# A hybrid decoder layer on eight cores: own-token products in plain fp32 column groups, raw rows turned, u and v rows fetched together three at a time, and memory values left unmade

## The chip, the cores and the metric

The kernel runs on all 8 cores of one Trainium2 chip (TRN2). Each core computes the output of 32 of the 256 tokens ("own" tokens); there is no exchange between the cores, so each of them computes the keys and values of all 256 tokens for itself. The metric is the device time in microseconds of the slowest core, from the first to the last instruction of the program, as the median of several runs. In the profile the engines are PE (TensorE matmul), PEld (its weight load), DVE (VectorE), ACT (ScalarE), POOL (GpSimd) and SP (SyncE, which here only issues DMAs).

## The reference, cut to what matters

```python
h_n = rmsnorm(h, norm_mix_g)                     # x is 256 x 1024, fp32 throughout
proj = h_n @ w_in                                # 1024 x 3072: q,k,v of group A, then q,k,v of group B
o_a = dilated_window_attention(rope(rmsnorm(q_a)), rope(rmsnorm(k_a)), v_a)      # 8 heads of 64
o_b = stick_breaking_attention(q_b, k_b, v_b)                                    # 8 heads of 64
h = h + concat(rmsnorm(o_a), rmsnorm(o_b)) @ w_out

h_n, mem_n = rmsnorm(h, norm_mem_g), rmsnorm(mem, norm_memtok_g)                 # mem is 256 x 1024
k, v = split(mem_n @ w_kv)                       # 4 heads of 128
p = softmax(rmsnorm(h_n @ w_q) @ rmsnorm(k).T * 128 ** -0.5)
h = h + (p @ v) @ w_o

q = rmsnorm(h, norm_ffn_g) @ w_q_peer            # PEER: 8 heads, 2 x 128 sub-keys each
top16 of 128 for both halves, top16 of the pair sums -> 16 experts a head, 128 a token
h = h + sum over experts of softmax(score) * gelu(x_n . u[expert]) * v[expert]   # u, v: 16384 x 1024
```

## The kernel before, in words

**Weights.** The weight matrices are cut into 16 units of 512 columns (K_B, Q_B, K_A, Q_A, V_B, V_A, K_MEM, OUT0, OUT1, V_MEM, Q_MEM, O_MEM, PEER0 to PEER3), each unit into two halves `a` of 128 x 2048 fp32 (1 MB). The list `ORDER` sets the sequence in which SP loads the 32 halves (L355) into a ring of 6 places; place n is loaded again once the semaphore `w_used` says that PE has finished half n-6. The list is written by hand, and so is the order of all work on every engine: nothing is scheduled by a program.

**Two kinds of product.** TensorE multiplies in a faster 32-bit form (fp32r). To keep fp32 accuracy each operand is split into a high part and a low part: ACT makes the high part of a weight half (`w_hi`, L810), then POOL (L406) or DVE (L1074) makes the low part in place (`ring_lo`). 30 of the 32 halves are split, 18 low parts by POOL and 12 by DVE. (1) *Row products* (L444, L464) make keys and values of all 256 tokens, as hi x hi + hi x lo + lo x hi, with 128-column stationary blocks of the normalised, turned input: K_B, K_A, V_B, V_A, K_MEM and V_MEM. (2) *Own-token products* (L476, in `project_own`) are for the 32 own tokens: the stationary block holds their high and low part side by side, 64 columns wide, and the moving operand is 512 columns of `w_hi`, then of `ring_lo`, so 8 matmuls a half; the two 32-row parts of the result are added by the matmul that turns it (L499, L495). O_MEM does the same at L700. Only PEER3 is done in plain fp32 (L489), which the profile records as two matmuls each, as all plain fp32 matmuls.

**The chain.** x is normalised by DVE (L1122), turned by PE (L518), split. Then keys and queries of B and A, values, the two attentions (DVE normalises K_A and Q_A in `norm_and_turn`, L1174 to L1192), the output projection, the memory attention (queries Q_MEM; scores L675; softmax; turn L681; product with the values `v_mem`, L688; O_MEM L700), then the PEER queries, key scores (L730) and the choice of experts in two halves of 16 (`choose`, L1330 to L1378, on DVE). Between the steps stand hand-placed waits; the row products of V_B, V_A, K_MEM and V_MEM are put into the gaps.

**Gathers.** POOL fetches for each of 32 expert columns j 128 rows of u and 128 rows of v (one for each partition; 4 KB each, 0.5 MB a gather) by indirect DMA (L423), 64 gathers in the order of the list `GATHERS`, into 20 places: 8 beside the ring, 12 in it once all weights are used. A place is free for a gather when DVE has taken the dot of its u, or PE its v. DVE takes the dots with the token (L1423), ACT the gelu in groups of four (L1025), DVE writes the weights into `spread` (L1433), PE multiplies them with the v rows (L759). The first group of four comes before the second `choose`, the rest behind it.

```python
for m, w in enumerate((hi_of(n), lo_of(n))):
    ins = pe.matmul(ps[0:PARTS, b, :], own[:, 4 * a + k].rearrange("p w t -> p (w t)"), w[:, k, :],
                    start=(first and k == 0 and m == 0), stop=(last and k == 3 and m == 1))
```

## Time and profile before

| | |
|---|---|
| time, median of 3 runs (range) | 325.75 us (322.33 to 327.69) |
| span of the profiled execution, slowest core (core 1) | 321.0 us |
| spans of the 8 cores in it | 308.9 to 321.0 us |
| cores 0 to 3, median span, granted clock | 318.2 us, 0.879 |
| cores 4 to 7, median span, granted clock | 310.3 us, 0.874 |
| busy: PE / PEld / DVE / ACT / POOL | 231.1 / 142.5 / 199.0 / 109.3 / 162.7 us |
| bytes moved by DMA | 72.40 MB, mean 226 GB/s |

The profile is of one execution and gives its span alone; the median of the timed runs is 4.75 us above that span. In what follows, times within the execution are us from the span's start on core 1. A busy PE isn't PE at its peak: matmuls overlap, so the cost of one is read from the distance between starts.

### The profile page before, as it was taken

What the parts mean: (1) busy time and instruction counts of PE and PEld (TensorE: products, weight loads), DVE (VectorE), ACT (ScalarE), POOL (GpSimd) and SP (SyncE); (2) the same over time, 40 slices, a digit from 0 to 9 for tenths busy, and PEclk for the clock granted to TensorE, in tenths of its full rate; (3) what the DMA queues carried; (4) which work ended last, traced back from release to release, by engine and by line L of the source; (5) the groups of instructions that cost most, each with busy time, mean ns of one, the idle gap of its engine ahead of it and who ended that gap; (6) DMA issues with size and microseconds to landing.
All of it is one profiled execution on the core that took longest, in us unless ns stands there. A gap on an engine that the chain in (4) does not pass through costs nothing.

```text
span 321.0 us, 2817 instructions; the slowest of 8 cores (308.9 to 321.0 us)
## 1 busy us (share of the span) xinstructions
PE 231.1 (72%) x950; PEld 142.5 (44%) x950; DVE 199.0 (62%) x446; ACT 109.3 (34%) x180; POOL 162.7 (51%) x96
## 2 busy tenths in 40 slices
PE   5199998997029779968949999576401996555666
PEld 5199776675028667654847673171000221110111
DVE  0386958989993824798963558463398954333432
ACT  2476679392053544526632442141002000000000
POOL 2055508529555419391653256577105777778100
PEclk9769999999657979995975999957955899999999
DMA  6899997836600308995630684999933999999970
GB/s 114 247 338 320 344 338 259 251 132 200 176 0 2 131 5 270 304 300 201 231 132 0 247 277 129 297 329 328 330 159 112 280 311 328 320 323 326 330 274 29
DMA packets 15550, 72.40 MB, mean 226 GB/s; under 512 B 1904, under 2 KB 2160, under 8 KB 11312
## 3 DMA queue, kind: packets, MB, share of 16 engines
q1 hardware_dynamic: 6032, 38.61, 37.6%
q0 software_dynamic: 9216, 33.56, 32.0%
q10 hardware_dynamic: 288, 0.07, 0.2%
q8 instruction: 7, 0.11, 0.1%
q14 instruction: 7, 0.06, 0.1%
HBM read 72.09 MB, written 0.13 MB: 225 GB/s over the span
## 4 chain that ended last, share of the span: by engine, by line
DVE 36%; PE 24%; DMA 14%; POOL 8%; ACT 6%; issue 5%; another core or an unknown queue 4%; SPq 3%; POOLq 0%; DVEq 0%; ACTq 0%
DMA room<-weights 8%; POOL room L423 8%; PE ps L759 7%; PE ps L444 6%; DMA room<-v_rows,expert_i 6%; DVE ring_lo L1074 5%; PE ps L476 4%; ACT w_hi L810 3%; DVE stage L1187 3%; DVE room L1423 3%; DVE junk L1374 2%; SPq L355 2%; DVE turned L1273 2%; DVE stage L1180 2%
## 5 line engine op out<-in xcount | busy, mean ns | idle before, releaser
L406 POOL TENSOR_TENSOR ring_lo<-room,w_hi 128x2048 fp32r<-128x2048 f32 x18 | 87.9, 4888 | 86.3 <-ACT w_hi L810 71.0
L759 PE MATMUL ps<-room,k_memt 128*32 128x512 f32 x128 | 60.8, 619 | 41.4 <-DVE k_memt L1433 18.9
L1423 DVE SCALAR_TENSOR_TENSOR room<-room,mem_rows 128x1024 f32<-128x1024 f32 x32 | 38.6, 1233 | 32.1 <-DMA room<-u_rows,expert_i 19.9
L810 ACT ACTIVATE w_hi<-room 128x2048 fp32r<-128x2048 f32 x29 | 55.1, 1909 | 9.7 <-DMA room<-weights 8.7
L759 PEld LDWEIGHTS ps<-room,k_memt 128*32 128x32 f32 x128 | 13.3, 113 | 88.3 <-issue 68.5
L423 POOL DMA_INDIRECT room<-u_rows,expert_i x32 | 33.0, 1032 | 28.2 <-DVE room L1423 17.6
L1074 DVE TENSOR_TENSOR ring_lo<-room,w_hi 128x2048 fp32r<-128x2048 f32 x12 | 35.9, 3002 | 13.0 <-ACT w_hi L810 13.0
L423 POOL DMA_INDIRECT room<-v_rows,expert_i x32 | 34.6, 1080 | 8.6 <-issue 8.1
L476 PE MATMUL ps<-w_hi,own 128*64 128x512 f32 x64 | 27.0, 422 | 3.9 <-DVE own L1095 3.8
L1025 ACT ACTIVATE acts<-dots 128x4 f32<-128x4 f32 (+1 forms) x9 | 1.8, 205 | 72.8 <-issue 48.8
L476 PE MATMUL ps<-ring_lo,own 128*64 128x512 f32 x64 | 26.6, 415 | 0.0
L444 PE MATMUL ps<-w_hi,x_hi 128*128 128x512 f32 x48 | 20.2, 420 | 2.7 <-POOL ring_lo L406 2.1
L444 PE MATMUL ps<-ring_lo,x_hi 128*128 128x512 f32 x48 | 19.4, 404 | 0.0
L444 PE MATMUL ps<-w_hi,x_lo 128*128 128x512 f32 x48 | 19.2, 401 | 0.0
L476 PEld LDWEIGHTS ps<-w_hi,own 128*64 128x64 f32 x64 | 9.1, 143 | 11.6 <-DVE own L1095 4.2
L444 PE MATMUL ps<-w_hi,m_hi 128*128 128x512 f32 x32 | 13.7, 428 | 0.0
L444 PE MATMUL ps<-ring_lo,m_hi 128*128 128x512 f32 x32 | 12.9, 403 | 0.0
L444 PE MATMUL ps<-w_hi,m_lo 128*128 128x512 f32 x32 | 12.8, 400 | 0.0
L1047 DVE TENSOR_SCALAR shifted<-mean_of 128x1 f32<-128x1 f32 (+4 forms) x7 | 1.1, 162 | 17.8 <-ACT root_of L777 17.7
L476 PEld LDWEIGHTS ps<-ring_lo,own 128*64 128x64 f32 x64 | 9.2, 144 | 5.9 <-issue 1.0
L444 PEld LDWEIGHTS ps<-w_hi,x_hi 128*128 128x128 f32 x48 | 9.4, 196 | 5.5 <-issue 3.6
L525 PE MATMUL ps<-ident 128*128 128x128 f32 x50 | 10.3, 381 | 1.6 <-POOL ident L391 1.6
(221 smaller groups left out, 379.4 us busy)
## 6 DMA issues: line engine op xcount, KB each, us to landing
room<-weights SPq DMA_DIRECT2D x32, 1024.0 KB, 8.8
x_rows<-x SPq DMA_DIRECT2D x2, 512.0 KB, 8.7
mem_rows<-mem SPq DMA_DIRECT2D x1, 1024.0 KB, 23.6
stage<-keys SPq DMA_DIRECT2D x1, 1024.0 KB, 8.6
const<-consts SPq DMA_DIRECT2D x1, 619.0 KB, 12.6
x_rows<-x SPq DMA_DIRECT2D x4, 128.0 KB, 7.4
gain_row<-ffn_gain_row SPq DMA_DIRECT2D x1, 512.0 KB, 7.7
room<-u_rows,expert_i POOLq DMA_INDIRECT x32
```

Of the source, the lines that this page charges most:

```text
L355: sp.dma_start(ring[n % WSLOTS], weights[n]).then_inc(w_loaded[n % WSLOTS], 16)
L406: pool.tensor_tensor(lo_of(n), raw_of(n), hi_of(n).bitcast(F32), ALU.subtract).then_inc(pool_lo_ready, 1)
L423: pool.indirect_dma_start(out=gathered[n % GSLOTS], out_offset=None, in_=(u_rows if table == "u" else v_rows), in_offset=bass.IndirectOffs ...
L444: ins = pe.matmul(bank(b + t), x_[:, 4 * a + k, t * P:(t + 1) * P], w[:, k, :], start=(a == 0 and k == 0 and m == 0), stop=(a == 1 and k = ...
L476: ins = pe.matmul(ps[0:PARTS, b, :], own[:, 4 * a + k].rearrange("p w t -> p (w t)"), w[:, k, :], start=(first and k == 0 and m == 0), sto ...
L525: pe.matmul(ps[:, b, 0:P], ident[:], ident[:], start=True, stop=True)
L759: ins = pe.matmul(ps[0:OWN, 5 + i, :], spread[:, j, :], gathered[n % GSLOTS][:, i * 512:(i + 1) * 512], start=(j == 0), stop=(j == COLS - 1))
L810: act.activation(hi_of(n), raw_of(n), ACT.Copy).then_inc(w_hi_ready, 1)
L1074: dve.tensor_tensor(lo_of(n), raw_of(n), hi_of(n).bitcast(F32), ALU.subtract).then_inc(dve_lo_ready, 1)
L1180: chain(dve.tensor_tensor(heads, heads, hgain[0:np_, w, :].unsqueeze(1).broadcast_to([np_, n, HD]), ALU.mult))
L1187: step.on(dve.tensor_tensor(four[i][:, t], a, b, ALU.mult))
L1423: dve.scalar_tensor_tensor(gathered[n % GSLOTS], gathered[n % GSLOTS], 1.0, x_rep, ALU.mult, ALU.mult, accum_out=dots[:, j:j + 1]).then_in ...
```

## The change: what it does

1. **Own-token products in plain fp32 column groups.** `project_own` takes the raw weights as loaded. For each of 4 k and each of 4 blocks c of 128 columns there is a matmul with the 32 own tokens as stationary block, whose 32 output rows stand at PSUM partitions 32c to 32c+31: 16 matmuls of 128 columns a half, in place of 8 of 512. O_MEM, the A and memory scores, the key scores and the sums of squares take the same form. The result (128 x 128) is turned by one transposition.
2. **Fewer splits.** Only K_B, K_A, V_B, V_A and K_MEM are split: 10 halves, 6 low parts by POOL and 4 by DVE. The splitting of the own tokens (`own_hi`, `own_lo`) is gone. The ring has 8 places, `w_hi` 3 in place of 5.
3. **Raw rows turned.** x and mem are turned as loaded, and their root is multiplied in later (`x_root_row`, the scales in `take_rows`, `mprobs_t`).
4. **Memory values not made.** In place of V_MEM as a row product, the probabilities are multiplied with the memory rows (L673, 16 matmuls), scaled by the gain on DVE (L1269), and V_MEM is applied to that as an own-token product (L683).
5. **Gathers.** u and v stand in one table `uv_rows` with rows of 8 KB: 30 gathers of 1 MB, then u and v of the last two columns apart (0.5 MB each), into 12 places. Each is issued only when the third gather before it has landed.

```diff
-ORDER += [(V_MEM, 0), (Q_MEM, 0), (Q_MEM, 1), (V_MEM, 1)]
-ORDER += [(u, a) for u in (O_MEM, PEER0, PEER1, PEER2, PEER3) for a in range(2)]
+ORDER += [(u, a) for u in (Q_MEM, V_MEM, O_MEM, PEER0, PEER1, PEER2, PEER3) for a in range(2)]
...
-WSLOTS = 6
-HI_SLOTS = 5
+WSLOTS = 8
+HI_SLOTS = 3
...
-SPLIT = range(NW - 2)
-DVE_LO = [1, 3, 4, 7, 8, 17, 18, 21, 23, 25, 27, 29]
+SPLIT = [n for n, (u, _) in enumerate(ORDER) if u in (K_B, K_A, V_B, V_A, K_MEM)]
+DVE_LO = [PLACE[half] for half in ((K_B, 1), (K_A, 0), (V_A, 0), (V_A, 1))]
...
+HALVED = 2
+GATHERS = [("uv", j) for j in range(COLS - HALVED)]
+GATHERS += [(table, j) for table in "uv" for j in range(COLS - HALVED, COLS)]
...
+FIRST_SLOTS = 4
+GSLOTS = FIRST_SLOTS + WSLOTS
+IN_FLIGHT = 3
...
             for n, (table, j) in enumerate(GATHERS):
...
+                    if FIRST_SLOTS <= j < GSLOTS:
+                        pool.wait_ge(w_used, NW - WSLOTS + j - FIRST_SLOTS + 1)
+                    if j >= GSLOTS:
+                        pool.wait_ge(v_used, j - GSLOTS + 1)
+                if n >= IN_FLIGHT:
+                    landed(pool, *GATHERS[n - IN_FLIGHT])
...
             def project_own(u, a, b, first, last):
 
                 n = PLACE[u, a]
-                parts_ready(n)
+                pe.wait_ge(w_loaded[n % WSLOTS], 16 * (n // WSLOTS + 1))
                 for k in range(4):
-                    for m, w in enumerate((hi_of(n), lo_of(n))):
-                        ins = pe.matmul(ps[0:PARTS, b, :], own[:, 4 * a + k].rearrange("p w t -> p (w t)"), w[:, k, :],
-                                        start=(first and k == 0 and m == 0), stop=(last and k == 3 and m == 1))
+                    for c in range(QUADS):
+                        ins = pe.matmul(ps[c * OWN:(c + 1) * OWN, b, 0:P], turned[:, 4 * a + k, :],
+                                        raw_of(n)[:, k, c * P:(c + 1) * P],
+                                        start=(first and k == 0), stop=(last and k == 3))
                 ins.then_inc(w_used, 1)
...
-            pe.wait_ge(taken[K_MEM], 1)
-            project_rows(V_MEM, 0, 6, (m_hi, m_lo), (0,))
-            turn_sums(out_parts, 1, (taken[OUT0], taken[OUT1]))
-            project_rows(V_MEM, 0, 6, (m_hi, m_lo), (1,))
+            turn_sums(1, (taken[OUT0], taken[OUT1]))
...
-            project_rows(V_MEM, 1, 6, (m_hi, m_lo), (1,))
             pe.wait_ge(m_probs, 1)
...
             pe.wait_ge(m_probs_t, 1)
-            for c in range(MH):
+            for k in range(KD):
                 for s in range(NT):
-                    ins = pe.matmul(ps[:, 1, c * OWN:(c + 1) * OWN], v_mem[:, s, c * P:(c + 1) * P],
-                                    mprobs_t[:, s, c * OWN:(c + 1) * OWN], start=(s == 0), stop=(s == 1))
-            ins.then_inc(m_out, 1)
+                    ins = pe.matmul(ps[:, 6 + k // 4, (k % 4) * P:][:, 0:P], mem_rows[:, s, k * P:(k + 1) * P],
+                                    mprobs_t[:, s, :], start=(s == 0), stop=(s == 1))
+                if k % 4 == 3:
+                    ins.then_inc(m_mix_turned, 1)
+            for a in range(2):
+                n = PLACE[V_MEM, a]
+                pe.wait_ge(m_mix_ready, a + 1)
+                pe.wait_ge(w_loaded[n % WSLOTS], 16 * (n // WSLOTS + 1))
+                for k in range(4):
+                    for c in range(MH):
+                        ins = pe.matmul(ps[c * OWN:(c + 1) * OWN, 1, 0:P], m_mixed[:, a, k, c * OWN:(c + 1) * OWN],
+                                        raw_of(n)[:, k, c * P:(c + 1) * P],
+                                        start=(a == 0 and k == 0), stop=(a == 1 and k == 3))
+                ins.then_inc(w_used, 1)
```

The order changes at three places that matter below. On DVE, from the B attention to the end of the K_A normalisation (`ring_lo` is a split, `soft_lo` belongs to B, `stage` holds K_A), before:

```order
L1202 SCALAR_TENSOR_TENSOR stage<-ps,stage 128x512
L1203 TENSOR_TENSOR stage<-stage,const 128x512
L1206 TENSOR_TENSOR soft_lo<-stage,soft_hi 128x512
L1174 TENSOR_TENSOR junk<-stage 128x1024
L1175 TENSOR_REDUCE mean_of<-junk 128x16
```

and now:

```order
L1163 SCALAR_TENSOR_TENSOR stage<-ps,stage 128x512
L1164 TENSOR_TENSOR stage<-stage,const 128x512
L1167 TENSOR_TENSOR soft_lo<-stage,soft_hi 128x512
L1033 TENSOR_TENSOR ring_lo<-room,w_hi 128x2048
L1135 TENSOR_TENSOR junk<-stage 128x1024
L1136 TENSOR_REDUCE mean_of<-junk 128x16
```

A split (V_A's first half) now stands ahead of the K_A normalisation; V_A's second stands behind that of Q_A. On PE, in the memory attention (`mprobs` the probabilities, `k_memt` the keys, `room` the ring), before:

```order
L681 MATMUL ps<-ident,mprobs 128x128 x2
L525 MATMUL ps<-ident 128x128 x3
L688 MATMUL ps<-mprobs_t,mem_rows 128x32 x8
L525 MATMUL ps<-ident 128x128 x3
L700 MATMUL ps<-w_hi,own_mem 64x512
```

and now:

```order
L656 MATMUL ps<-ident,k_mem 128x128 x8
L507 MATMUL ps<-ident,parts_sb 128x128
L664 MATMUL ps<-k_memt,qm 32x256 x4
L668 MATMUL ps<-ident,mprobs 128x128 x2
L673 MATMUL ps<-mprobs_t,mem_rows 128x128 x16
L683 MATMUL ps<-room,normed 32x128 x32
L507 MATMUL ps<-ident,parts_sb 128x128
L532 MATMUL ps<-ident 128x128 x3
L699 MATMUL ps<-room,own_mem 32x128 x32
```

The row products that stood between these steps are gone, and 16 + 32 matmuls stand in the chain itself between the turned probabilities and O_MEM. On POOL, behind the constants, before:

```order
L406 TENSOR_TENSOR ring_lo<-room,w_hi 128x2048 x4
L400 CAST later_r<-const 128x512
L406 TENSOR_TENSOR ring_lo<-room,w_hi 128x2048 x7
L404 MEMSET stage 128x2560
L334 TENSOR_TENSOR stage<-stage 128x4
L423 DMA room<-u_rows,expert_i 128x1024 x5
L423 DMA room<-v_rows,expert_i 128x1024
```

and now, all of its work to the end:

```order
L415 TENSOR_TENSOR ring_lo<-room,w_hi 128x2048 x3
L413 CAST later_r<-const 128x512
L340 TENSOR_TENSOR stage<-stage 128x4
L436 DMA room<-uv_rows,expert_i 128x2048 x30
L443 DMA room<-uv_rows,halved_i 128x1024 x4
```

POOL has three splits ahead of the cast and three behind it, where 18 stood, and 34 gathers where 64 stood.

## Rows read from the trace of the kernel before

**Rows 1.** The page, chain of waits: shares of the span by line.
```profile
DMA room<-weights 8%; POOL room L423 8%; PE ps L759 7%; PE ps L444 6%; DMA room<-v_rows,expert_i 6%; DVE ring_lo L1074 5%; PE ps L476 4%; ACT w_hi L810 3%; DVE stage L1187 3%; DVE room L1423 3%; DVE junk L1374 2%; SPq L355 2%; DVE turned L1273 2%; DVE stage L1180 2%
```

**Rows 2.** The page, 40 slices of 8.0 us: DMA busy tenths and GB/s.
```profile
DMA  6899997836600308995630684999933999999970
GB/s 114 247 338 320 344 338 259 251 132 200 176 0 2 131 5 270 304 300 201 231 132 0 247 277 129 297 329 328 330 159 112 280 311 328 320 323 326 330 274 29
```

**Rows 3.** Stretches: length, busy PE PEld DVE ACT POOL, PE clock, DMA share, GB/s.
```profile
57.00:106.00 49.00, 31.85 (x138) 25.07 (x138) 41.65 (x66) 19.55 (x29) 28.23 (x6) 0.83 0.42 121
106.00:126.50 20.50, 16.80 (x86) 14.06 (x86) 10.82 (x18) 9.19 (x14) 10.09 (x3) 0.92 0.43 145
126.50:152.50 26.00, 22.21 (x95) 14.22 (x94) 20.13 (x26) 13.82 (x18) 14.28 (x4) 0.87 0.81 260
152.50:172.50 20.00, 15.82 (x80) 14.03 (x78) 13.36 (x15) 9.46 (x13) 9.43 (x2) 0.81 0.40 145
172.50:192.00 19.50, 19.29 (x103) 13.24 (x102) 10.50 (x12) 8.74 (x12) 9.65 (x2) 0.93 0.64 215
243.00:313.00 70.00, 46.83 (x101) 10.20 (x102) 35.61 (x68) 1.64 (x8) 44.47 (x40) 0.95 0.92 299
```

**Rows 4.** Timeline, POOL and DVE, 70 to 96 us: start, length, instruction.
```profile
70.04 14.57 POOL L406 TENSOR_TENSOR ring_lo<-room,w_hi 128x2048 fp32r<-128x2048 f32 x3 [6.81 <-ACT w_hi L810]
91.42 4.50 POOL L406 TENSOR_TENSOR ring_lo<-room,w_hi 128x2048 fp32r<-128x2048 f32 x1 [6.82 <-ACT w_hi L810]
...
70.07 5.62 DVE L1180 TENSOR_TENSOR stage<-stage,hgain 128x1024 f32<-128x1024 f32 x1
75.72 9.78 DVE L1187 TENSOR_TENSOR stage<-stage,cossin 128x64 f32<-128x64 f32 x8
90.67 0.62 DVE L1187 TENSOR_TENSOR stage<-stage,cossin 32x64 f32<-32x64 f32 x4
91.46 4.53 DVE L1192 TENSOR_TENSOR stage<-stage 32x64 f32<-32x64 f32 x1
```

**Rows 5.** Timeline of DVE in the memory part: blocked and free instructions.
```profile
140.95 4.29 DVE L1273 TENSOR_TENSOR turned<-normed,gain 128x128 f32<-128x128 f32 x1
160.70 4.11 DVE L1307 SCALAR_TENSOR_TENSOR peak<-peak,root_of 128x1 f32<-128x1 f32 x1
179.06 0.29 DVE L1273 TENSOR_TENSOR turned<-normed,gain 128x128 f32<-128x128 f32 x1
```

**Rows 6.** Timeline of PE: prices of matmuls, by distance between starts.
```profile
31.80 0.39 PE L476 MATMUL ps<-w_hi,own 128*64 128x512 f32 x1
35.24 0.39 PE L476 MATMUL ps<-ring_lo,own 128*64 128x512 f32 x1
...
50.00 0.68 PE L554 MATMUL ps<-ident,x_rows 32*128 32x32 f32 x8
...
189.89 2.05 PE L730 MATMUL ps<-stage 128*128 128x128 f32 x16
...
197.60 6.62 PE L489 MATMUL ps<-room,turned 128*32 128x512 f32 x15
```

**Rows 7.** The page, DMA: gather queue, and loads with us to landing.
```profile
q0 software_dynamic: 9216, 33.56, 32.0%
...
room<-weights SPq DMA_DIRECT2D x32, 1024.0 KB, 8.8
```

**Rows 8.** Timeline, the gather phase, with idle time before and its releaser.
```profile
194.23 1.11 POOL L423 DMA_INDIRECT room<-u_rows,expert_i  x1 [0.39 <-DVE expert_i L1394]
...
229.70 0.50 DVE L1330 MAX8 stage<-ps 128x8 f32<-128x128 f32 x2 [10.15 <-remote]
...
243.26 1.68 POOL L423 DMA_INDIRECT room<-u_rows,expert_i  x1 [17.55 <-DVE room L1423]
...
312.89 5.31 PE L759 MATMUL ps<-room,k_memt 128*32 128x512 f32 x12 [0.18 <-DMA room<-v_rows,expert_i]
```

625 lines of the change are left out of this document (290 added, 335 removed).

## The prediction

> **What bounds the kernel now.** I read the chain of waits first, then the slices, then stretches and the timelines of DVE, PE and POOL. The chain [rows 1] is spread over DMA, POOL's gathers, four kinds of PE work and DVE: no engine bounds the whole. The slices [rows 2] show two phases. Up to about 192 us the DMA engines stand idle four times (0, 2, 5 and 0 GB/s), so there the chain of compute decides. From 194 us [rows 8] the gathers run at 320 to 330 GB/s with one hole (159, 112): that phase is DMA's, and it begins when the first expert is known. So two numbers matter: when the first gather is issued (194.2), and how long the gathers last (194.2 to 312.9, where PE takes the last v rows [rows 8], 118.7 us); 8.1 us follow.
>
> **The chain before the gathers.** What stands out is DVE behind POOL [rows 4]. While POOL's three splits run (70.04 to 84.61), a product of 128x1024 takes 5.62 us and eight small ones 9.78; four of those take 0.62 when POOL is idle. The same at 91.42/91.46 (4.53 us for 64 columns), and later 4.29 against 0.29 for L1273 and 4.11 for one column in L1307 [rows 5]. DVE waits for the whole of POOL's split, about 4.5 us. The change leaves POOL 6 of its 18 splits. I go stretch by stretch [rows 3].
>
> *0 to 57 us: 0.* The row products of K_B and K_A and their splits stay, the first products still wait for the same loads. The root of x now passes through a diagonal, PE and ACT before Q_B; that and the later K_A splits (ACT makes them behind the sine) cost some 4 us, and normalising before turning, gone, gives about as much.
>
> *57 to 106: -14.* Gone from DVE: 5.62 - 1.2 (L1178, of the same shape, is free at about that) = 4.4; 9.78 - 8 x 0.155 = 8.5; 4.53 - 0.2 = 4.3; and the Q_A normalisation on 128 columns instead of 512 saves some 2. Added: two splits by DVE, 2.3 each. Together -14.6. PE has 31.85 busy of 49 us, so it could give up to 17: it does not take the gain away.
>
> *106 to 126.5: -4.* One such block of 4.5 us (the own split L1095, gone) lies on the chain; PE is busy 16.8 of 20.5 us with K_MEM and attention, which stay.
>
> *126.5 to 152.5: -10.* Gone: two pieces of V_MEM, 12 matmuls at 0.228 = 2.7 us each, 5.5; L1273's waits, 4.0 and 2.2; the own splits, 1.2. Added: the squares of the memory keys (2.4 us of DVE), which V_MEM had covered, and 6 own halves at the new price.
>
> *152.5 to 172.5: 0.* Gone: L1307's 4.0, a DVE split, the V_MEM row products (2 x 2.7) and the old product with the values (3.3). Added on the path: 16 matmuls of 128 columns, each two records at 0.113 (L730: 2.05 - 0.3 over 15 starts [rows 6]) = 3.6 us, or twice that at the lower clock (the granted clock is 0.81 here [rows 3], and PE will do less before it than now: its row products are gone); DVE's gain, 0.7; V_MEM, 2 halves; one more turn.
>
> *172.5 to 192: -2.* Two waits for weights and their splits go (DMA runs ahead with 8 places), and 4 PEER halves and O_MEM come at the new price.
>
> **The new own half** is the unknown price. Before, a half is 8 matmuls: (35.24 - 31.80) / 15 = 0.229 us each [rows 6], 1.84 us. Now it is 16 plain fp32 matmuls of 128 columns, 32 records. *Upper bound:* if the four column groups do not run beside each other, 32 x 0.113 = 3.6 us (the rate of L730, which fills the array; L489 gives the same per column, (6.62 - 0.59) / 14 = 0.43 for 512). *Lower bound:* if all four run together, a quarter, 0.9 us. Between lies the rate at which PE starts small instructions: L554's pairs of load and matmul follow each other at (0.68 - 0.22) / 7 = 0.065 us, so 32 x 0.065 = 2.1 us. I take 2.1, as the two records of one matmul cannot run together and the queue is in order; the groups then overlap about two deep. The stretches above hold 14 such halves: OUT 4, Q_MEM 2, V_MEM 2, O_MEM 2, PEER0 and PEER1 4; they are in the sums at 2.1. For all 14 the bounds give +21 and -17 us.
>
> The Trainium skill (TensorEngine Tiling, Theoretical Speedup) says that a stationary operand of at most 32 columns allows four tiles side by side, up to four times the speed; by it a half would be 0.9 us and the sum 17 us lower. The same page (Tiling Modes, Key Properties) says that a change of tiling mode drains the engine, which speaks against single small groups between full-width matmuls; no row here has either.
>
> Together -30: the first gather at 164.
>
> **DMA does not stand in the way there.** The 32 MB of weights and 4 MB of x, memory, keys and constants need some 3.2 us a MB at 320 GB/s, 120 us from about 8 us on; with own halves released by PE directly, the last loads wait for O_MEM, and are there before PEER2 needs them.
>
> **The gathers: -13.** All gather packets took 32.0% of 16 engines' span [rows 7], 102.7 us if no engine idles, and the 33.56 MB are the same. The hole of 232 to 243 us came from the second `choose`, late by 10.15 us for a reason that the trace calls remote, while the 20 places were full and POOL waited 17.55 us for DVE [rows 8]. After the change 16 experts are 16 MB, 51 us of transfer. The second choice needs about 14 us (scores, x, dots) + 11 after group 0, so expert 16 is known some 35 us after the first issue, and v of column 4, whose place gather 16 takes, is used about 46 us after it, just before gather 16's turn (47). Three in flight are 3 MB, 9.6 us of transfer, against some 3 us for issue and latency: enough to keep the queue filled. So 102.7 + 3 = 105.5 instead of 118.7. If the 10 us stall returns, about 5 us come back.
>
> **The end: -2.** PE now has three columns to multiply after the last landing (12 records, 5.3 us); with v of the last two columns last, two.
>
> **The sum.** 321.0 - 30 - 13 - 2 = 276 for the span of the slowest core. The timed median before stands 4.75 us above its profiled span; the same distance gives **281 us**, 45 less than 325.75.
>
> **Rivals.**
> *Groups one after another* (3.6 us a half): speaks for it that no row shows two matmuls at once; 281 + 21 = 302. Chance 0.13.
> *Groups fully side by side* (0.9): 281 - 17 = 264. This is the page's rule; against it stands the pace of 0.065 us a pair. Chance 0.12.
> *The memory part is slower than I say,* because PE works at the lower clock through all of it: the mix 7.2 instead of 3.6, V_MEM, O_MEM and PEER0 at up to 1.5 us more a half, and ACT or DVE late in one place: +10 to 15, 294. Chance 0.10.
> *The cap throttles.* A weight load takes 8.8 us from issue to landing with several queued [rows 7]; three in flight at latency L give a gather every L/3. At L = 9.6 nothing is lost, at L = 11.5 0.6 us x 32 = 20 us, 301 in all (chance 0.07). It turns the result over where 45 us are lost, 1.4 us a gather, so at L = 14: every gather 4.7 us, 326 or more, slower from 332, which is L = 14.6. One engine of the 16 that lags would do that, since all must land. Against it: the queue before, unbounded, kept 320 to 330 GB/s with all engines busy [rows 2], and 9.6 us of transfer cover 3 us of issue. Chance 0.03 for reaching that.
> *It doesn't do what it says:* DVE's waits stay since the six splits left fall on the same spots (V_B's second split under the B attention, K_MEM's under A's): the 14 of the second stretch shrinks to 5, 290. Chance 0.08.
>
> **The numbers.** The forecast has 0.47. A measurement of this kernel tells about 2% from no change (6.5 us). Range 262 to 301: it takes in both bounds of the new half and the two smaller rivals, and leaves out the throttled cases and some of each end. Faster by over 2% (under 319) 0.95, within 2% 0.02, slower 0.03.
>
> **What would show it.** First gather near 164 (each stretch end: A values by 92, K_MEM by 108, Q_MEM by 124, first `choose` by 162); starts of own records 0.065 us apart (0.113: one after another; 0.03: all together); DVE's products of K_A at 1.2 and 0.15 us each; the gather phase 105 us with no slice under 300 GB/s; POOL's idle time ended by landings. The forecast is wrong if own halves take over 3 us, if the gather phase takes over 112, or if the first gather comes after 175.

## The result

The changed kernel takes **256.51 us** (median of 4 runs, 255.30 to 258.81) where the kernel before, on the same chip, takes 326.34 (322.33 to 327.69): a ratio of 0.789, 95% interval 0.782 to 0.796. The forecast was 281 with a range of 262 to 301. It named the right sign and fell short of the size: 45 us forecast, 70 measured, and the time lies below the range. The same kernel ran in two later sets on other chips, with medians of 261.00 and 257.65, ratios 0.800 (0.784 to 0.816) and 0.799 (0.794 to 0.803). So experiments are compared with 256 to 261, and by the time of their first gather, which moves less. In some executions, whatever the kernel, the cores of one die show a lower granted clock and take longer, and the times of the changed kernel and of the experiments are medians of the executions without that (one alone for two_groups and rows4k_nocap, two for uv_nocap, uv_cap2 and dve_more).

The page of the changed kernel (core 4, span 254.7 us), chain of waits by line, then DMA busy tenths and GB/s in 40 slices of 6.4 us, then the gather queue:

```profile
DMA room<-uv_rows,expert_i 24%; PE ps L464 13%; PE ps L752 10%; PE ps L496 4%; PE ps L484 3%; ACT w_hi L804 3%; DMA gain<-cols 3%; DVE room L1379 3%; DVE ring_lo L1033 3%; PE ps L673 2%; DVE junk L1325 1%; DVE x_lo L1039 1%; ACT m_hi L809 1%; PE ps L699 1%; PE ps L683 1%
...
DMA  6999999999910883999799599999999999999950
GB/s 154 317 318 344 336 336 348 340 340 314 344 82 3 252 274 133 288 310 337 273 296 315 185 270 304 359 322 337 338 331 342 323 340 350 325 338 324 326 170 21
...
q0 software_dynamic: 4896, 33.56, 39.7%
```

Against [rows 1, 2]: gathers and the work on them are now the largest part of the chain; the K_A and Q_A normalisation (L1180, L1187 before) is out of the list; the DMA engines stand idle once (82 and 3 GB/s, 70 to 83 us) and not four times; the hole in the gathers is gone. The gather packets took 39.7% of 254.7 us, 101.1 us, against 102.7 before [rows 7].

Where the time came from is read best at seven points that both kernels pass, each a start of an instruction on PE or POOL, in the mean of the eight cores (us; worked out from the timelines):

| point | before | after | stretch: forecast | stretch: measured |
|---|---|---|---|---|
| V_B's first product | 56.7 | 49.0 | 0 | -7.7 |
| A values turned (L613, L612 now) | 104.1 | 83.4 | -14 | -13.0 |
| first product of OUT | 124.8 | 98.8 | -4 | -5.3 |
| memory keys turned (L661, L656 now) | 149.7 | 109.7 | -10 | -14.0 |
| O_MEM | 170.8 | 125.3 | 0 | -5.5 |
| first gather | 192.7 | 138.3 | -2 | -8.9 |
| end | 314.4 | 251.8 | -15 | -8.2 |

The columns of stretches add up to -45 and -62.6; the rest of the 70 us is that the slowest core was 6.6 us behind the mean before (die 0 by the hole) and is 2.9 behind now, and that the timed median stands 1.8 us above the profiled span where these runs have 5.3 before.

Core 4 in stretches (the columns of [rows 3]):

```profile
0.00:49.70 49.70, 40.07 (x339) 36.25 (x339) 22.33 (x66) 27.56 (x58) 17.57 (x19) 0.90 0.95 311
49.70:84.40 34.70, 29.15 (x142) 22.71 (x139) 23.71 (x58) 16.29 (x28) 9.14 (x2) 0.90 0.65 216
84.40:99.80 15.40, 15.40 (x93) 12.86 (x91) 4.71 (x15) 4.98 (x10) 4.61 (x1) 1.00 0.78 260
...
126.10:139.90 13.80, 10.75 (x226) 8.84 (x224) 3.68 (x20) 1.73 (x7) 0.23 (x2) 0.94 0.95 299
139.90:245.50 105.60, 67.57 (x262) 19.04 (x261) 65.22 (x243) 10.32 (x32) 41.73 (x34) 0.81 0.95 315
...
247.60:248.00 0.40, 0.40 (x3) 0.08 (x2) 0.00 (x0) 0.00 (x0) 0.00 (x0) 1.00 0.00 0
```

From 49.7 to 84.4 DVE is busy 23.7 us where [rows 3] has 41.7 for the same work, and PE 29.2 of 34.7. From 84.4 to 99.8 PE never pauses: there, and there only, PE is the bound. The last gathered bytes move at 247.6 us (0 GB/s behind it), 107.7 us after the first gather on this core.

PE's timeline, own products, mix and key scores:

```profile
27.95 1.95 PE L496 MATMUL ps<-room,turned 128*32 128x128 f32 x64
...
117.47 5.47 PE L673 MATMUL ps<-mprobs_t,mem_rows 128*128 128x128 f32 x32 [0.70 <-DVE mprobs_t L1265]
122.86 1.95 PE L683 MATMUL ps<-room,normed 128*32 128x128 f32 x64
...
136.88 0.66 PE L722 MATMUL ps<-stage 128*32 128x128 f32 x13 [2.76 <-issue]
```

Two halves are 64 records, with (1.95 - 0.27) / 63 = 0.027 us from start to start in the mean. The records start in sets of four, one set every 0.109 us (shown below), and a half is 8 sets: **a half takes 0.87 us**, where I took 2.1. The key scores are 16 records, 3 ahead of a pause of 2.76 us and 13 behind it. DVE in the K_A normalisation:

```profile
60.06 1.21 DVE L1135 TENSOR_TENSOR junk<-stage 128x1024 f32<-128x1024 f32 x1
...
65.04 1.23 DVE L1141 TENSOR_TENSOR stage<-stage,gain 128x1024 f32<-128x1024 f32 x1
66.30 1.17 DVE L1148 TENSOR_TENSOR stage<-stage,cossin 128x64 f32<-128x64 f32 x8
```

1.23 for 5.62 and 1.17 for 9.78 [rows 4], as forecast.

### The profile page after: what moved, and what is told of

Same layout as the page of the kernel before. It is cut to its first block, busy times and chain, and to the rows that moved or that the text cites. A ratio compares the mean times of both kernels' runs of the same rounds, so it can differ in the third digit from the quotient of the medians.

```text
span 254.7 us, 3642 instructions; the slowest of 8 cores (249.4 to 254.7 us)
## 1 busy us (share of the span) xinstructions
PE 188.0 (74%) x1398; PEld 116.8 (46%) x1398; DVE 133.8 (53%) x439; ACT 66.9 (26%) x153; POOL 73.3 (29%) x57
## 3 DMA queue, kind: packets, MB, share of 16 engines
q0 software_dynamic: 4896, 33.56, 39.7%
## 4 chain that ended last, share of the span: by engine, by line
PE 38%; DMA 27%; DVE 21%; ACT 8%; issue 5%; SPq 0%; POOLq 0%; DVEq 0%; ACTq 0%
DMA room<-uv_rows,expert_i 24%; PE ps L464 13%; PE ps L752 10%; PE ps L496 4%; PE ps L484 3%; ACT w_hi L804 3%; DMA gain<-cols 3%; DVE room L1379 3%; DVE ring_lo L1033 3%; PE ps L673 2%; DVE junk L1325 1%; DVE x_lo L1039 1%; ACT m_hi L809 1%; PE ps L699 1%; PE ps L683 1%
## 5 line engine op out<-in xcount | busy, mean ns | idle before, releaser
L436 POOL DMA_INDIRECT room<-uv_rows,expert_i x30 | 35.8, 1195 | 57.2 <-DMA room<-uv_rows,expert_i 45.4
L415 POOL TENSOR_TENSOR ring_lo<-room,w_hi 128x2048 fp32r<-128x2048 f32 x6 | 27.8, 4633 | 53.7 <-ACT w_hi L804 50.4
L496 PE MATMUL ps<-room,turned 128*32 128x128 f32 x576 | 20.1, 291 | 3.4 <-DVE turned L1233 2.6
L496 PEld LDWEIGHTS ps<-room,turned 128*32 128x32 f32 x576 | 16.9, 117 | 5.8 <-DVE turned L1233 2.8
L804 ACT ACTIVATE w_hi<-room 128x2048 fp32r<-128x2048 f32 x9 | 17.0, 1906 | 0.9 <-DMA room<-weights 0.9
L340 POOL TENSOR_TENSOR stage<-stage 128x4 f32<-128x4 f32 x1 | 0.2, 199 | 46.9 <-DVE stage L1308 46.9
L464 PEld LDWEIGHTS ps<-w_hi,x_lo 128*128 128x128 f32 x48 | 10.0, 209 | 2.3
L464 PEld LDWEIGHTS ps<-ring_lo,x_hi 128*128 128x128 f32 x48 | 10.0, 209 | 1.9
L1033 DVE TENSOR_TENSOR ring_lo<-room,w_hi 128x2048 fp32r<-128x2048 f32 x4 | 9.1, 2287 | 3.2 <-ACT w_hi L804 3.2
L484 PE MATMUL ps<-x_hi,w_hi 128*128 128x256 f32 x32 | 5.9, 357 | 3.5 <-DVE w_hi L1084 3.5
L443 POOL DMA_INDIRECT room<-uv_rows,halved_i x4 | 5.9, 1481 | 4.9 <-DMA room<-uv_rows,expert_i 4.6
```

What stands on the lines that cost most here:

```text
L415: pool.tensor_tensor(lo_of(n), raw_of(n), hi_of(n).bitcast(F32), ALU.subtract).then_inc(pool_lo_ready, 1)
L436: pool.indirect_dma_start(out=place, out_offset=None, in_=uv_rows, in_offset=bass.IndirectOffsetOnAxis(ap=expert_i[:, j // TOPK, j % TOPK: ...
L443: pool.indirect_dma_start(out=place[:, w * D:(w + 1) * D], out_offset=None, in_=halves, in_offset=bass.IndirectOffsetOnAxis(ap=halved_i[:, ...
L464: ins = pe.matmul(bank(b + t), x_[:, 4 * a + k, t * P:(t + 1) * P], w[:, k, :], start=(a == 0 and k == 0 and m == 0), stop=(a == 1 and k = ...
L484: ins = pe.matmul(ps[:, b + c // 2, (c % 2) * SEQ:][:, 0:SEQ], w[:, k, c * P:(c + 1) * P], x_[:, 4 * a + k, :], start=(a == 0 and c % 2 == ...
L496: ins = pe.matmul(ps[c * OWN:(c + 1) * OWN, b, 0:P], turned[:, 4 * a + k, :], raw_of(n)[:, k, c * P:(c + 1) * P], start=(first and k == 0) ...
```

## The experiments

All kernels are edits of the changed kernel unless said otherwise. "First gather" and "end" are means of the eight cores in one profiled execution. The changed kernel itself has 138.3, 140.8 and 139.1 for its first gather in three profiles, mean 139.4, so a difference under 2 us is not read.

| kernel | time, us | first gather | from there to the end |
|---|---|---|---|
| before | 326.3 | 192.7 | 121.7 |
| changed, three sets | 256.5, 261.0, 257.7 | 138.3, 140.8, 139.1 | 113.5, 115.2, 113.4 |
| c_outer | 266.3 | 145.8 | 115.4 |
| two_groups | 260.4 | 139.0 | 114.4 |
| pool_more | 283.6 | 163.1 | 114.6 |
| both_undone | 285.4 | 165.7 | 115.8 |
| x_wait | 262.7 | 143.4 | 114.4 |
| more_rows | 259.0 | 139.0 | 113.4 |
| dve_more | 264.4 | 144.0 | 115.8 |
| all_back | 292.6 | 173.2 | 114.6 |
| early_splits | 263.5 | 143.0 | 115.2 |
| splits_dve | 254.5 | 134.2 | 114.0 |
| spans2 | 259.0 | 139.7 | 113.6 |
| uv_nocap | 258.4 | 137.6 | 113.3 |
| uv_cap2 | 279.7 | 140.2 | 133.4 |
| rows4k_nocap | 268.8 | 138.4 | 122.0 |
| rows4k_cap6 | 266.8 | 140.3 | 117.5 |
| before_cap6 | 319.7 | 194.6 | 119.3 |

### Why a half takes 0.87 us: c_outer, two_groups

```diff
-                for k in range(4):
-                    for c in range(QUADS):
+                for c in range(QUADS):
+                    for k in range(4):
```

> The changed kernel with the two loops of project_own exchanged: the same 16 matmuls a half, but the four of one column group now follow each other, so that neighbours in the queue work on the same 32 columns of the array. Theory A (a half takes 0.92 us because neighbours in different column groups run beside each other): a half goes to 32 x 0.113 = 3.6 us, starts about 0.11 us apart; 14 such halves stand ahead of the first gather, so it moves from 140 to about 140 + 14 x 2.7 = 177 us and the time from 256.5 to about 292 us. Theory B (a record with only 32 stationary columns costs 0.03 us wherever it stands): nothing changes, 256 us. A side question: PE idles 0.7 to 3.2 us inside the first key scores on all cores with no releaser in the trace. If that is PE's own instructions being fetched, the gap shrinks or goes here, since PE gets through its instructions more slowly.

two_groups has, in place of these loops:

```diff
+                for k, c in [(k, 2 * p + i) for p in range(2) for k in range(4) for i in range(2)]:
```

> The changed kernel, project_own in another order: first all k of column groups 0 and 1 in turn, then all k of groups 2 and 3, so neighbours always differ, but a group comes back after one other matmul instead of after three. Theory A (four run beside each other, each takes about 0.113 us a record): only two are beside each other, a half takes 1.8 us, starts 0.057 us apart, first gather at 140 + 14 x 0.9 = 153 us, time about 269 us. Rival (PE starts a small matmul every 0.03 us as long as its neighbour is in another group, and depth does not matter): a half stays at 0.92 us and the time at 256 us.

PE's timeline, the same two halves of Q_B, of c_outer (core 2) and of two_groups (core 4):

```profile
26.67 4.33 PE L496 MATMUL ps<-room,turned 128*32 128x128 f32 x64
```

```profile
28.51 2.49 PE L496 MATMUL ps<-room,turned 128*32 128x128 f32 x64
```

Start to start that is (4.33 - 0.27) / 63 = 0.064 us in the mean where neighbours share a group, (2.49 - 0.27) / 63 = 0.035 with two groups in turn, 0.027 with four. The means hide how it comes about. These are the records (in brackets behind PE's busy time) that have started within 0.45 and within 0.90 us of the first, in the changed kernel, two_groups and c_outer, those of L496 alone:

```profile
27.95:28.40 0.45, 0.45 (x16) 1.00 1.09 428
27.95:28.85 0.90, 0.90 (x32) 1.00 1.09 401
...
28.51:28.96 0.45, 0.45 (x8) 1.00 0.75 282
28.51:29.41 0.90, 0.90 (x24) 1.00 0.97 319
...
26.67:27.12 0.45, 0.45 (x4) 1.00 0.62 182
26.67:27.57 0.90, 0.90 (x12) 1.00 0.82 250
```

In the first 0.45 us one group starts 4 records, two start 8, four start 16. So a group starts a record every 0.11 us in any order, which is the pace of L730, and the groups run fully beside each other, their records some 7 ns apart. In the second 0.45 us c_outer starts 8 and two_groups 16: the groups that are next in the queue have begun before the ones ahead are through. The record that signals the end of the first half bears this out: in c_outer it is the 35th of the 64 by its start and in two_groups the 38th, where matmuls started strictly in their order would make it the 32nd, as it is in the changed kernel. The trace does not name a record's column group, so that each chain of 8 records is one group is a reading, but it accounts for all 64.

Theory A of c_outer therefore has the pace of a group right (0.11 us) and is wrong in that exchanging the loops ends the overlap: not quite two groups still overlap (0.11 / 0.064). Its mean of 0.064 is near the 0.065 of my middle value, which I had from another kind of instruction (L554), so that much is luck. c_outer is the kernel that my forecast priced: it costs 6.4 us at the first gather against the changed kernel's mean of 139.4, and 5 to 10 us in time, not the 37 expected. In two_groups two halves take 2.49 us where the changed kernel takes 1.95. Its first gather is not later, and its time lies within the 256 to 261 of the changed kernel: theory A's 153 and 269 us are refuted. The rival is nearer in time (256 expected, 260.4 in one run) and wrong on the pace, as depth does matter (0.035 against 0.027).

The Trainium skill (TensorE: Matmul & The Clock Gate, "Wait — 56ns, not 53.3ns?") says that 128 columns follow each other 55.6 ns apart at the high clock and that matmuls never start under some 25 ns apart. The trace agrees with neither for these plain fp32 records: 109 ns within a column group, and 7 ns between the starts of different groups.

In c_outer PE's gap inside the key scores (2.76 us above; 0.7 to 3.2 on the eight cores) is gone on all eight cores; more on it at the end.

### What POOL's splits cost: pool_more, both_undone

```diff
+                if n in (PLACE[K_B, 0], PLACE[K_A, 1]):
+                    more_work(dead[0])
+                if n == PLACE[V_B, 1]:
+                    pool.wait_ge(mem_rooted, NT)
+                    more_work(dead[1], 2)
+                if n == PLACE[K_MEM, 1]:
+                    for used in MORE:
+                        pool.wait_ge(w_used, used)
+                        more_work(dead[2])
```

(more_work is one `pool.tensor_tensor` of 128x2048 from `ident` into memory that is dead at the time. The cut leaves out two waits that ACT gets for that memory; no idle time of ACT, DVE or PE in the trace ends at one of the twelve.)

> The changed kernel with 12 more subtractions of 128x2048 on POOL, each as long as one of its splits (4.6 us), writing memory that is dead at the time and that nobody reads: one behind K_B's and one behind K_A's split, two behind V_B's second (57 to 67 us, where DVE normalises K_A), eight behind K_MEM's, each when PE has finished a given half up to PEER1's first. Nobody waits for their results. Theory A (DVE cannot start while such a POOL instruction runs, and the 12 that the change took away were worth the time between the stretches): DVE's products L1139/L1141 in the K_A normalisation go from 1.24 to up to 5.6 us, small DVE instructions of 0.2 to 0.3 us in the output projection and the memory part show 4 us, and the first gather comes 15 to 30 us later, the time is 272 to 287 us. Rival (the gain before the gathers is the shorter PE work alone, and DVE's long instructions before were due to its own operands): DVE's durations and the time stay, 256 to 259 us.

Core 2: DVE beside two of them (59.2 to 68.9 us) and in the output projection, and the stretch from 100 to 138 us:

```profile
59.23 9.66 POOL L425 TENSOR_TENSOR normed<-ident 128x2048 f32<-128x2048 f32 x2
...
59.75 5.69 DVE L1059 TENSOR_TENSOR ring_lo<-room,w_hi 128x2048 fp32r<-128x2048 f32 x1
65.36 4.62 DVE L1161 TENSOR_TENSOR junk<-stage 128x1024 f32<-128x1024 f32 x1
...
116.31 3.45 DVE L1041 SCALAR_TENSOR_TENSOR root_of<-newton_tmp,root_of 128x1 f32<-128x1 f32 x1
```

```profile
100.00:138.00 38.00, 23.95 (x280) 19.02 (x278) 25.25 (x40) 6.57 (x23) 15.44 (x5) 0.65 0.79 241
```

A product of 128x1024 takes 4.62 us instead of 1.21, an instruction on one column 3.45 instead of 0.16. The first gather comes 23.7 us later than 139.4: theory A. These twelve last 3.6 us where POOL has nothing against it, the real ones 4.6, so 23.7 is rather too little. Part of the price may go through TensorE's clock, which no run separates: in this stretch it was granted 0.65 of 2.4 GHz on this core, with PE busy for 24.0 us, against 0.91 in the changed kernel's core 4 with 27.3 busy. In all_back below, where PE is busy for 34.9, it is 1.00. From the first product of OUT to the first gather, the same stage in all three, the mean of the eight cores is 0.70 against 0.89, and 0.98 in all_back. The Trainium skill (SBUF — State Buffer, "SBUF: two separate sides") describes a port pair that DVE and GpSimd share under an exclusive lock, where a DVE instruction with two inputs in SBUF blocks fully against a GpSimd one that reads SBUF; the rows agree (4.62 for 1.21 us).

> The changed kernel with both edits undone that proved dear: own products with the four matmuls of a column group behind each other (alone: first gather 7.5 us later, time 9.8 us more) and twelve more subtractions on POOL (alone: 24.9 and 27.5 us). Theory (the two lie on different stretches of one chain and add): first gather 30 to 33 us later than 138.3, so 168 to 171 us, time 290 to 295 us. The rest of the 54.4 us by which the first gather came sooner, 21 to 24 us, would then belong to the other parts (raw rows turned, memory values not made, shorter turns and key scores, fewer splits by ACT and DVE). Rival (they hide each other, because DVE's waits and PE's longer work fall together): under 28 us later.

Both together (the two edits above) come to 165.7, 26.3 us later than 139.4, where the two alone give 23.7 + 6.4. The rival holds: they hide each other in part.

### The first product, the row products of V_MEM, DVE's splits: x_wait, more_rows, dve_more, all_back

```diff
+            pe.wait_ge(x_scaled, NT)
             project_cols(K_B, 0, 6)
```

> The changed kernel with one wait added: PE does not begin the K_B products before both roots of x are ready, as in the kernel before, where x had to be normalised before it was turned. K_B's products began at 19.0 us there and at 13.5 us in the changed kernel. Theory (the root leaving the way of the first product is where the 7.7 us before V_B's start come from, with the shorter own halves of Q_B and Q_A): K_B begins 3 to 6 us later, V_B's start and the first gather move by as much, time 3 to 6 us more. Rival (V_B's start is set by weights and their splits anyway): V_B's start within 1 us.

PE's timeline of x_wait (core 7):

```profile
19.05 3.78 PE L484 MATMUL ps<-x_hi,w_hi 128*128 128x256 f32 x16 [7.58 <-DVE root_of L1016]
```

K_B begins at 18.7 us in the mean of the cores (19.05 on this one), 5.5 us later than in the changed kernel (13.2). V_B's start moves from 49.0 to 54.5, the first gather by 4.0 from 139.4. Held. But the wait puts back more than the change took: in the kernel before K_B began at 16.8 in the mean of the cores, and the 19.0 of my expectation was core 1 alone. The change gained 3.6 us there.

```diff
+            def more_rows():
+                n = PLACE[K_MEM, 1]
+                for i in range(12):
+                    pe.matmul(bank(7), (m_hi, m_hi, m_lo)[i % 3][:, 4 + i // 3, 0:P], hi_of(n)[:, i // 3, :],
+                              start=(i == 0), stop=(i == 11))
```

> The changed kernel with PE work put back where the row products of V_MEM stood: four times 12 matmuls of 128x512 (2.7 us each at full clock), one behind the take of K_MEM, one behind the turned sums, one behind the turned memory queries, one behind the memory scores. Their results are not used, and no weights are loaded or split for them. Theory A (in the kernel before these pieces lay on the chain, as my forecast had for all four, 10.9 us): first gather 8 to 11 us later. Theory B (they filled time in which PE waits anyway for ACT and DVE, 1.6 to 2.6 us at a time in the changed kernel): under 6 us later, less what a higher clock behind them gives back.

First gather at 139.0, nothing: theory B. My forecast had booked these four pieces as 10.9 us on the chain. PE waits there anyway, and its clock behind them is higher: 0.96 in the mean of the cores from OUT to the first gather, against 0.89. Both together make the work free.

```diff
             join_squares(4 * OWN, 4)
+            more_lo(2)
...
             gained(2, 0, ffn_gain)
+            more_lo(2)
```

(more_lo is one `dve.tensor_tensor` of 128x2048 into dead memory; three more stand between these.)

> The changed kernel with seven subtractions of 128x2048 put back on DVE (2.3 us each) at the places where the kernel before had seven splits between B's and A's output and the first choice: two behind the squares of A's output, one behind the root for the memory queries, one behind the memory queries' gain, one before O_MEM's sum, two ahead of the first choice. They write memory that is dead there, and nobody waits for them. Theory A (DVE is on the chain there, so nearly each costs its length): first gather 8 to 16 us later. Theory B (they stood where DVE waits anyway): under 4 us later.

144.0: 4.6 us for 16 us of work, just over theory B's bound of 4 and far below theory A's 8.

> The changed kernel with all of it put back together: POOL's and DVE's extra subtractions, the wait for x's roots, the order of the own products by column group, and the four pieces of row products. One by one the first three without DVE's came to 24.9, 5.1 and 7.5 us, POOL's with the own products to 27.4, the row products to nothing. Theory (they share waits): first gather at 176 to 188 us, and 5 to 16 us of the 54.4 stay with what no run put back. Rival (each of the rest, once the others are there, lies on the chain in full): 190 us or more.

173.2 us, and 292.6 in time, with the timed runs within 0.2 us of each other. This is 3 us sooner than the theory's range. Put back together, what was undone is 33.8 of the 53.3 us between 139.4 and 192.7 (sum of the single ones: 23.7 + 6.4 + 4.0 - 0.4 + 4.6 = 38.3). **The other 19.5 us belong to what no run undid**, give or take 2: x_wait's part is 1.9 us too much, and all_back is spared PE's pause in the key scores, 2.0 us in the mean of the changed kernel's cores. The traces name candidates, but that is reading, not showing: waits of PE for split weights (0.65, 2.06 and more before, now for 10 halves only), turns by one transposition instead of 8 or 16 matmuls (L499 took 1.97 us), and the split of the own tokens (L1095, 4.52 us at 108.9).

### What is left of the collisions: early_splits, splits_dve

```diff
-DVE_LO = [PLACE[half] for half in ((K_B, 1), (K_A, 0), (V_A, 0), (V_A, 1))]
+DVE_LO = [PLACE[half] for half in ((K_B, 1), (K_A, 0), (V_B, 1), (V_A, 0), (V_A, 1))]
...
             mem_hi(1)
+            weights_hi(V_A, 1)
...
+            weights_lo(PLACE[V_B, 1])
             dve.wait_ge(b_soft_hi, 1)
...
             norm_and_turn(k_a, range(NT), 1, 20, ka_normed)
+            weights_lo(PLACE[V_A, 1])
```

> The changed kernel with two splits elsewhere. V_B's second goes from POOL to DVE, into the 2.6 us that DVE waits for ACT ahead of soft_lo (in the changed kernel POOL's split stretches soft_lo from 0.7 to 2.9 us). V_A's second is made by DVE straight behind the K_A normalisation instead of behind that of Q_A, with its high part made by ACT some 13 us sooner, and PE takes the first tile of V_A's second half ahead of turning Q_A (PE idles 2.9 us for this split at 72 us and falls to half clock behind it). Theory (the chain is still DVE's splits and POOL's hold on DVE here): soft_lo at 0.7 us, K_A turned 2.4 us sooner, the A values 4 to 6 us sooner, first gather at 133 to 135 us, time 4 to 6 us less than after_again. Rival (PE or the loads take over at once, since PE is busy for 36 of these 50 us and the ring is full): first gather at 137 to 138 us, no difference beyond 1 us.

The A values are turned at 79.3 us instead of 83.4, as expected, but OUT starts at 102.3 instead of 98.8. Timelines of POOL and DVE (core 5):

```profile
54.77 0.69 DVE L1168 TENSOR_TENSOR soft_lo<-stage,soft_hi 128x512 fp32r<-128x512 f32 x1
...
80.24 4.58 POOL L415 TENSOR_TENSOR ring_lo<-room,w_hi 128x2048 fp32r<-128x2048 f32 x1 [31.78 <-ACT w_hi L804]
...
81.37 3.73 DVE L1191 SCALAR_TENSOR_TENSOR stage<-stage,const 128x256 f32<-128x256 f32 x1
```

soft_lo is at 0.69 us (2.86 in the changed kernel). But K_MEM's splits, which DVE had passed nearly without harm, now meet the A softmax: 3.73 us for an instruction of 0.41. A collision was moved, not removed: the first gather comes at 143.0 where 133 to 135 was expected, and the time is 263.5 us where the changed kernel on the same chip has 261.0. So splits_dve takes K_MEM's two from POOL as well:

```diff
+DVE_LO = [PLACE[half] for half in ((K_B, 1), (K_A, 0), (V_B, 1), (V_A, 0), (V_A, 1), (K_MEM, 0), (K_MEM, 1))]
...
             root_of_sums(20, NT * NH, P, HD)
+            weights_hi(K_MEM, 0)
...
             mem_lo(1)
+            weights_lo(PLACE[K_MEM, 0])
...
             group_gained(0, 4)
+            weights_lo(PLACE[K_MEM, 1])
```

> early_splits with K_MEM's two splits on DVE too: POOL keeps three (K_B's first, K_A's second, V_B's first), done by 47 us. K_MEM's first is split by DVE behind m_lo, where it waits for the A scores, the second behind the gain of B's output; ACT makes K_MEM's high parts sooner. In early_splits POOL's two splits at 75 and 80 us stretched two DVE instructions of the A softmax from 0.4 to 3.7 and 4.8 us, and the 3.9 us gained at the A values were gone at OUT. Theory (that collision ate the gain): no DVE instruction of the softmax over 1 us, OUT starts 4 to 7 us sooner than in the changed kernel, first gather 4 to 7 us sooner, time 252 to 257 us where after_again2 has 256 to 262. Rival (DVE's own work, 2.3 us a split more, or PE, which has 12 matmuls a tile to do there, sets the pace): OUT within 2 us of the changed kernel.

DVE in its A softmax (core 3):

```profile
72.58 2.28 DVE L1031 TENSOR_TENSOR ring_lo<-room,w_hi 128x2048 fp32r<-128x2048 f32 x1
...
78.34 0.41 DVE L1190 SCALAR_TENSOR_TENSOR stage<-stage,const 128x256 f32<-128x256 f32 x1
79.26 0.42 DVE L1190 SCALAR_TENSOR_TENSOR stage<-stage,const 128x256 f32<-128x256 f32 x1
```

OUT starts at 94.7 us, the first gather comes at 134.2, and the time is 254.53 (253.32 to 256.43, 5 runs) where the changed kernel on the same chip has 257.65 (256.20 to 258.72, 6 runs). It is the fastest kernel of this study, by 1.2% (254.53 / 257.65 = 0.988). The two ranges touch over 0.2 us, and I have no interval for this ratio; the two against the kernel before are 0.791 (0.786 to 0.796) and 0.799 (0.794 to 0.803).

### The end: spans2

```diff
-SPANS = [(j, j + GROUP) for j in range(0, COLS - GROUP, GROUP)] + [(j, j + 2) for j in range(COLS - GROUP, COLS, 2)]
+SPANS = [(0, GROUP)] + [(j, j + 2) for j in range(GROUP, COLS, 2)]
```

> The changed kernel with the experts weighed in groups of two columns instead of four from column 4 on, so that PE gets its v rows earlier. In the changed kernel PE starts the last six columns and more (32 records, 13.7 us at full clock, partly at half clock) only at 235.5 us and works on them without a pause to 252.0 us, 6 us after the last row has landed. Theory A (the end is PE's backlog, which the groups of four make): PE ends 2 to 4 us sooner, time 253 to 254.5 us. Rival (the end is set by the last landing, and the extra small DVE and ACT instructions, about 0.9 us a group, cost as much as they give): 256 to 258 us.

259.0 us, and 113.6 from first gather to end: theory A falls. PE's last two pieces (core 2) wait for their rows:

```profile
249.91 1.88 PE L752 MATMUL ps<-room,k_memt 128*32 128x512 f32 x4 [0.44 <-DMA room<-uv_rows,halved_i]
252.64 1.88 PE L752 MATMUL ps<-room,k_memt 128*32 128x512 f32 x4 [0.85 <-DMA room<-uv_rows,halved_i]
```

On this core PE waits for the last 0.5 MB until 6.4 us after its issue (246.21), and such waits stand on five of the eight cores. What theory A wanted does happen: PE ends 2.2 us behind the last landing in the mean of the cores, against 3.6 in the changed kernel (4.4 on its core 4, where I had read 6). But the last landing comes 108.7 us behind the first gather where the changed kernel has 107.2, so nothing is left of it. Why it comes later no run shows.

### The gathers: uv_nocap, uv_cap2, rows4k_nocap, rows4k_cap6, before_cap6

```diff
-IN_FLIGHT = 3
+IN_FLIGHT = 99
```

> The changed kernel without the rule that a gather waits for the third one before it (the 12 places and the experts alone hold POOL back). In the kernel before, on cores 0 to 3 one engine stood still for 6.7 to 10.2 us at 211 to 230 us, with nothing in the trace that it waited for, while 10 gathers or more were in the queue; the second choice, and the gathers behind it, came late by that. In the changed kernel no core shows such a stop. Theory A (a deep queue of gathers holds up something else that an engine needs, and the limit of three is what takes that away): stops of over 5 us come back between the first gather and some 30 us behind it, on some cores, and the time is 260 to 268 us. Rival (the stops had to do with the 64 short gathers or with chance, the limit of three does nothing): no stops, 255 to 258 us, or up to 2 us less since the queue never drains.

uv_cap2 has 2 there.

> The changed kernel with two gathers in flight in place of three. In it a gather takes 8.7 us from issue to landing with three in flight, and they are issued 3.1 to 3.2 us apart, which is 1 MB at about 330 GB/s. Theory A (three keep the DMA engines full, and the latency without queueing is well under 6 us): with two, a gather takes 6 to 6.5 us, they are issued 3.1 to 3.4 us apart, the time is 256 to 262 us. Rival (most of the 8.7 us is latency, as my prediction's rival of a throttling limit says): two in flight come every 4.3 us, 30 gathers cost 33 us more, 290 us.

```diff
-GATHERS = [("uv", j) for j in range(COLS - HALVED)]
+GATHERS = [(table, j) for j in range(COLS - HALVED) for table in "uv"]
...
-IN_FLIGHT = 3
+IN_FLIGHT = 999
```

> The changed kernel with u and v of each column fetched by two gathers of 0.5 MB (rows of 4 KB) behind each other, 64 in all, and no limit on how many are in flight but the 12 places (of u and v each). Between the first gather and the end the changed kernel needs 113.4 us (mean of the cores). Theory A (DMA moves 33.5 MB at the same rate whether rows are 4 or 8 KB, POOL's issue of 1.2 us a gather is hidden either way, so what the fetching together gives is nothing and what the limit gives is the missing stops): 113 us if no stops come, 118 to 123 us with them, time 256 to 266 us. Rival (rows of 8 KB move faster than rows of 4 KB): over 3 us longer than uv_nocap even on cores without a stop.

rows4k_cap6 has 6 there.

> As rows4k_nocap (u and v in gathers of 0.5 MB), but each gather waits for the sixth before it: 3 MB in flight. Without the limit, the four cores of one die had stops of 5 to 19 us on DVE and ACT in the first 30 us of the gathers, and the time was 273 us; the 1 MB gathers without limit had none. Theory A (64 gathers without a limit make the queue so long that what an engine needs waits in it): no stops, 257 to 262 us. Rival (the gathers of 4 KB rows are slower or dearer to issue, limit or not): 268 us or more, and the phase from first gather to end over 120 us on cores without stops too.

before_cap6 is the kernel before with

```diff
+                if n >= 6:
+                    pool.wait_ge(gather_done[(n - 6) % GSLOTS], 16 * ((n - 6) // GSLOTS + 1))
```

> The kernel before with one wait added on POOL: each gather (0.5 MB) waits until the sixth before it has landed, so 3 MB are in flight at most. Theory A (the stops of 6.7 to 10.2 us on cores 0 to 3 come from a deep queue of gathers): they go, cores 0 to 3 end as early as cores 4 to 7 do (309 to 312 us against 317 to 321), the hole in the gathers shrinks, and the time falls from 325 to 313 to 318 us. Rival (the limit costs throughput with rows of 4 KB, or the stops have another cause): 325 us or more, with the two dies as far apart as before.

Without the limit nothing changes: 113.3 us from first gather to end, no stop, 258.4 us. With two in flight the phase takes 133.4 us, 20 more. The pages' gather rows (median us from issue to landing) of uv_nocap and then of uv_cap2:

```profile
room<-uv_rows,expert_i POOLq DMA_INDIRECT x30, 22.0
```

```profile
room<-uv_rows,expert_i POOLq DMA_INDIRECT x30, 6.9
```

With two in flight a gather still takes 6.9 us, one comes every 3.5 us at best, and the slices of its page show 220 to 302 GB/s. Neither theory had that. An estimate from these rows: the latency without a queue is somewhat under 6.9 us, so three in flight (8.7 us, one in 2.9) is just enough, and two is not. The rival of the prediction on a throttling limit was one step away.

The stops came back with the short gathers. Core 5 of rows4k_nocap, then die medians of before_cap6:

```profile
156.10 0.17 DVE L1322 TENSOR_SCALAR halved_i<-stage 128x4 int32<-128x4 f32 x1 [7.14 <-issue]
...
164.83 0.17 DVE L1322 TENSOR_SCALAR halved_i<-stage 128x4 int32<-128x4 f32 x1 [5.06 <-remote]
...
194.75 0.31 ACT L971 ACTIVATE stage<-stage,root_of 128x16 f32<-128x16 f32 x1 [15.32 <-remote]
```

```profile
die 0 (median of its cores): 314.0 us, clock 0.849
die 1 (median of its cores): 313.8 us, clock 0.861
```

I count as a stop an idle time of over 5 us on any engine behind the first gather, with no releaser in the trace (leaving out ACT's waits for the dots and for the first numbers of the choice, which every core has). In the four profiles with gathers of 0.5 MB throughout there are some on 4 cores without a limit (before, die 0; rows4k_nocap, die 1) and on 1 core with it (rows4k_cap6, before_cap6). In the 16 profiles with gathers of 1 MB there is none on any of the eight cores up to 250 us, limit or not. Theory A of uv_nocap falls with that: with 1 MB the limit isn't what removes them; with 0.5 MB it thins them out. before_cap6 gains 1.5% (ratio 0.985, 0.977 to 0.994) and its dies end together, but its 319.7 us lie above the 313 to 318 expected. rows4k_cap6 was expected without stops at 257 to 262 us and has one core with stops and 266.8. So most of the change's gain in this phase, 8 us, is the fetching of u and v together: it takes the phase from 122.0 to 113.3 us without a limit and from 117.5 to 113.5 with 3 MB in flight. Most of that is the stops: on the four cores of rows4k_nocap that have none the phase takes 115.6 us, on the four others 128.4. What in 64 short gathers holds up DVE or ACT stays open.

## Why the prediction was wrong

By its own steps, against the table of points:

- **0 to 57 us, forecast 0, measured -7.7.** The step that failed most clearly. I set 4 us for the root's new way against the gain of turning raw rows. K_B's first product comes 3.6 us sooner, and the root's new way shows no cost, since the root is first needed behind 14 us of K_B products. In x_wait a delay of 5.5 us there comes out whole at V_B's start. The four own halves of Q_B and Q_A, which I left out of this stretch, make c_outer 1.0 later than the changed kernel here. Some 3 of the 7.7 us stay open.
- **57 to 106, -14 against -13.0**, and **106 to 126.5, -4 against -5.3**: right, in size and by the rows (1.23 and 1.17 us). pool_more brings 6.7 of the first back (its two meet a split and one product instead of the product and the eight small ones).
- **The new own half, 2.1 forecast, 0.87 measured**: at the lower bound, 0.9, to which I gave 0.12. The argument for the middle was that two records of one matmul cannot run together and the queue is in order, so that the groups overlap about two deep. Its first half stands (one record every 0.11 us in a group); its conclusion is refuted, since with neighbours in different groups all four run abreast, 16 records in 0.45 us. Not quite two deep is what c_outer has, and there the queue is not in order either (the 35th record signals the first half). It holds a half at 2.06 in the mean of two and shows what the wrong term was worth: 6.4 us at the first gather, some 8 without the pause that c_outer is spared. My bound gave 17 for 14 halves, because I charged every half to the chain.
- **126.5 to 152.5, -10 against -14.0.** At my price (c_outer) it is -7.7. The items of my list add up to -8.9, not -10 (12.9 gone, 2.4 and 6 x 0.26 added). The 5.5 us for two pieces of V_MEM were no gain (more_rows), the waits behind POOL were.
- **152.5 to 172.5, 0 against -5.5.** My own list has 15.0 us gone (4.0, 2.3, 5.4 and 3.3) against 9.5 added; I wrote 0 for fear of the low clock. Its 5.4 for V_MEM was free work, its fear was half right: the mix took 5.47 us, not 3.6.
- **172.5 to 192, -2 against -8.9.** Missed: O_MEM took 5.2 us before, in part at half clock, and takes 1.95; the four PEER halves took 7.5 and take 3.6, and at my price (c_outer) the stretch still has -6.9. Turns shrink with the same form. The key scores do not: 0.49 and 0.66 us of work with the pause between make 3.9 on core 4, where they took 2.05 [rows 6].
- **The gathers and the end, -15 against -8.2 in the mean of the cores**, and 126.8 to 114.8 on the slowest. 105.5 us for the gathers was near (107.7 to the last landing on core 4, 107.2 in the mean); the hole went, and was worth less than I took from core 1, as four cores had none: from first gather to end die 0 went from 126.1 to 113.2 us and die 1 from 117.3 to 113.8. The end did not get shorter, 7.1 us behind the last landing on core 4.
- The 4.75 us between span and median were 1.8.

On the slowest cores it adds up: 24.4 us missing ahead of the first gather (164.2 against 139.9), 3.1 less behind it (111.8 forecast, 114.8 measured), 2.9 in the distance to the median: 24.2, which is 280.75 less 256.51. With the half at its lower bound and the rest as it was, the forecast would have been 264, still 7 us above. And at the price I took, which is c_outer, the first gather comes 46.9 us sooner than before, not 30: so 17 us of the miss lie in the other terms, above all in the stretches that I put at 0, 0 and -2. The rival with the lower bound follows the Trainium skill (TensorEngine Tiling (Array Packing), Theoretical Speedup), and on that the trace agrees: 0.87 us. The drain between tiling modes that the Trainium skill names (TensorEngine Tiling (Array Packing), Key Properties) shows as 0.1 us at most: OUT's first own product starts 0.32 us behind a row product (99.52 and 99.84 us on core 4), where row products follow each other in 0.23.

The main cause named, DVE behind POOL, is shown: POOL's work put back costs 24 of the 53 us. What was too small was the sum around it, and 19.5 us of that have no run behind them.

## What to carry to other kernels

Where DVE stands behind a POOL instruction, take POOL's work off whatever it meets, and look where the next collision falls when a chain gets shorter: early_splits lost its gain to one, splits_dve kept it. Products with 32 stationary columns belong in alternating column groups, with neighbours in the queue in different groups: two halves take 1.95 or 4.33 us by the order of two loops. Before booking removed PE work as a gain, ask whether PE waits there anyway: 10.9 us of row products were worth nothing, and a wait of 5.5 us ahead of the first product cost 5.5 at V_B and 4.0 at the first gather.

## What the runs showed of the hardware that I had not expected

- PE pauses 0.7 to 3.2 us inside the key scores of the changed kernel on all cores, with nothing it waits for, and the trace shows one instruction packet landing in that time (133 to 137 us on core 4). PE has just run some 250 short instructions in 3.7 us. With the slower c_outer the pause is gone. In more_rows PE has 48 more matmuls ahead of this place, and the pause (0.4 to 2.9 us, on all eight cores) now falls inside PEER1's products. But counted from the program's start it has hardly moved: it stands behind PE's 1103rd record in the changed kernel and behind the 1104th in more_rows, on every core. Core 4 of the one up to 136 us and core 1 of the other up to 134 us, both within the pause, with the records in brackets:

```profile
0.00:136.00 136.00, 110.97 (x1103) 0.91 0.84 273
```

```profile
0.00:134.00 134.00, 120.10 (x1104) 0.91 0.84 272
...
134.97 1.62 PE L502 MATMUL ps<-room,turned 128*32 128x128 f32 x42 [2.20 <-issue]
```

So it belongs to a place in PE's stream of instructions and not to the work done there. That fits PE running ahead of its own instructions; no run tested it by itself.

- A column group of 32 columns starts a plain fp32 record every 0.11 us, groups start theirs some 7 ns apart, and a later group's matmuls start before an earlier group's are through.
- Gathers of 0.5 MB bring stops of 5 to 19 us to engines that do not touch them, on the cores of one die (on one core with 3 MB in flight at most), with gathers of 1 MB none: 4 profiles of 4 against 0 of 16.
- TensorE's clock follows the chain: from 100 to 138 us 0.65 was granted with POOL's extra work, 0.91 without it, and 1.00 with it where PE had more to do (all_back). So work that fills a wait of PE can cost nothing (more_rows), and a wait taken from PE may give more than its length, which no run shows by itself.
